# Per-head sums of squares as pairs of rounded products, with the keys' sums three tiles behind and all head scales beside the gate tiles

## What was changed

Each tile of squares is now split by ScalarE (a rounded copy, the high part) and GpSimd (square less high part, the low part), and two rounded products take the place of the fp32 one. The membership matrix is repeated eight times to 128 rounded columns, by GpSimd, once. The queries stay one tile behind and have one place for their parts; the keys are three tiles behind with four places, and the last three sums stand beside value tiles 0 to 2. The queries' sums stay in bank 3, the keys' move to bank 6. The keys' roots come three value tiles later (sum and root beside tile 3, inverse beside 4, parts beside 5 and 6). The first head scale moves from the last value tile to gate tile 0, and all eight stand beside gate tiles 0 to 6, two of them beside tile 5, with banks 6 and 7 for the second. One cut of index scores moves from value tile 1 to value tile 0.

```diff
--- before.py
+++ after.py
@@ -1287,33 +1287,48 @@
 class HeadSquares(Beside):
 
 
-    def __init__(self, k, name, x, member, bank_rows, sq, at, loads, behind=1):
-        self.k, self.x, self.member, self.to, self.sq, self.at, self.loads = k, x, member, bank_rows, sq, at, loads
-        self.behind, self.places = behind, 2 * behind
+
+    def __init__(self, k, name, x, member, bank, sq, high_to, low_to, at, member_made, behind=1):
+        self.k, self.x, self.member, self.bank, self.sq, self.at = k, x, member, bank, sq, at
+        self.high_to, self.low_to, self.member_made, self.behind = high_to, low_to, member_made, behind
+        self.places = len(high_to)
         self.squared, self.summed = k.sig(name + "_squared").take(MT), k.sig(name + "_summed").take(MT)
+        self.high, self.low = k.sig(name + "_square_high").take(MT), k.sig(name + "_square_low").take(MT)
 
     def act(self, act, n):
-        k = self.k
+        k, i = self.k, n % self.places
         act.wait_ge(k.sig("tile_steps").sem, self.at(n))
+        if n >= 2:
+            act.wait_ge(self.low.sem, self.low.at(n - 1))
+        k.nc.scalar.activation(self.sq[:, n % 2, :], self.x[:, n, :], ACT.Square).then_inc(self.squared.sem, 1)
         if n >= self.places:
             act.wait_ge(self.summed.sem, self.summed.at(n + 1 - self.places))
-        k.nc.scalar.activation(self.sq[:, n % self.places, :], self.x[:, n, :], ACT.Square).then_inc(self.squared.sem, 1)
+        act.wait_ge(self.squared.sem, self.squared.at(n + 1))
+        k.nc.scalar.activation(self.high_to[i], self.sq[:, n % 2, :], ACT.Copy).then_inc(self.high.sem, 1)
+
+    def pool(self, pool, n):
+        k, i = self.k, n % self.places
+        pool.wait_ge(self.high.sem, self.high.at(n + 1))
+        k.nc.gpsimd.tensor_tensor(self.low_to[i], self.sq[:, n % 2, :], self.high_to[i].bitcast(F32),
+                                  ALU.subtract).then_inc(self.low.sem, 1)
 
     def add(self, pe, m):
-        k = self.k
+        k, i = self.k, m % self.places
         if m == 0:
-            self.loads.wait(pe)
-        pe.wait_ge(self.squared.sem, self.squared.at(m + 1))
-        k.nc.tensor.matmul(self.to, self.member[:, m, :], self.sq[:, m % self.places, :], start=(m == 0),
-                           stop=(m == MT - 1)).then_inc(self.summed.sem, 1)
+            self.member_made(pe)
+        pe.wait_ge(self.high.sem, self.high.at(m + 1))
+        k.nc.tensor.matmul(self.bank, self.member[:, m, :], self.high_to[i], start=(m == 0), stop=False)
+        pe.wait_ge(self.low.sem, self.low.at(m + 1))
+        k.nc.tensor.matmul(self.bank, self.member[:, m, :], self.low_to[i], start=False, stop=(m == MT - 1)).then_inc(self.summed.sem, 1)
 
     def pe(self, pe, n):
         if n >= self.behind:
             self.add(pe, n - self.behind)
 
-    def rest(self, pe):
-        for m in range(MT - self.behind, MT):
-            self.add(pe, m)
+    def rest(self, pe, n):
+
+        if n < self.behind:
+            self.add(pe, MT - self.behind + n)
 
 
 class HeadRoots(Beside):
@@ -1326,14 +1341,13 @@
         self.var, self.std = k.sig("heads_var").take(1), k.sig("heads_std").take(1)
 
     def pe(self, pe, n):
-        if n == 0:
-            self.squares.rest(pe)
+        self.squares.rest(pe, n)
 
     def dve(self, dve, n):
         k, r = self.k, self.rows
         if n == self.after_sum:
             dve.wait_ge(self.squares.summed.sem, self.squares.summed.at(MT))
-            k.nc.vector.tensor_scalar(self.rs[r, 0, :], self.squares.to, 1.0 / HD, EPS, ALU.mult, ALU.add).then_inc(self.var.sem, 1)
+            k.nc.vector.tensor_scalar(self.rs[r, 0, :], self.squares.bank[r, :], 1.0 / HD, EPS, ALU.mult, ALU.add).then_inc(self.var.sem, 1)
         if n == self.invert:
             dve.wait_ge(self.std.sem, self.std.at(1))
             k.nc.vector.reciprocal(self.rs[:, 1, :], self.rs[:, 0, :]).then_inc(k.sig("heads_inv").sem, 1)
@@ -1358,29 +1372,38 @@
 class HeadScales(Beside):
 
 
-    def __init__(self, k, q, kk, parts, spread, gq, gk, ahead):
-        self.k, self.q, self.kk, self.parts, self.spread, self.gq, self.gk, self.ahead = k, q, kk, parts, spread, gq, gk, ahead
-        self.out, self.scaled = k.sig("heads_spread").take(2 * ahead[1]), k.sig("heads_scaled").take(2 * ahead[1])
+
+    def __init__(self, k, q, kk, parts, spread, gq, gk, places, free):
+        self.k, self.q, self.kk, self.parts, self.spread, self.gq, self.gk = k, q, kk, parts, spread, gq, gk
+        self.places, self.free = places, free
+        self.out, self.scaled = k.sig("heads_spread").take(2 * MT), k.sig("heads_scaled").take(2 * MT)
+
+    def bank(self, i, j):
+        return self.k.ps[4 + 2 * i + j]
 
     def pe(self, pe, n):
-        k, m = self.k, self.ahead[0].get(n)
-        if m is None:
-            return
-        if m == 0:
-            pe.wait_ge(k.sig("heads_inv_low").sem, 2)
-        i = m - self.ahead[2]
-        for j, r in ((0, slice(0, 48)), (1, slice(64, 112))):
-            pe.wait_ge(self.scaled.sem, self.scaled.at(2 * (i - 1) + j + 1))
-            k.nc.tensor.matmul(k.ps[4 + j], self.spread[r, m, :], self.parts[r, :], start=True, stop=True).then_inc(self.out.sem, 1)
+        k = self.k
+        for i, m in enumerate(self.places.get(n, ())):
+            if m == 0:
+                pe.wait_ge(k.sig("heads_inv_low").sem, 2)
+            if i == 1:
+                self.free(pe)
+            else:
+                pe.wait_ge(self.scaled.sem, self.scaled.at(2 * m))
+            for j, r in ((0, slice(0, 48)), (1, slice(64, 112))):
+                k.nc.tensor.matmul(self.bank(i, j), self.spread[r, m, :], self.parts[r, :], start=True, stop=True).then_inc(
+                    self.out.sem, 1)
 
     def dve(self, dve, n):
-        k, m = self.k, self.ahead[0].get(n)
-        if m is None:
-            return
-        i = m - self.ahead[2]
-        for j, (x, gain) in enumerate(((self.q, self.gq), (self.kk, self.gk))):
-            dve.wait_ge(self.out.sem, self.out.at(2 * i + j + 1))
-            k.nc.vector.scalar_tensor_tensor(x[:, m, :], x[:, m, :], gain, k.ps[4 + j], ALU.mult, ALU.mult).then_inc(self.scaled.sem, 1)
+        k = self.k
+        for i, m in enumerate(self.places.get(n, ())):
+            for j, (x, gain) in enumerate(((self.q, self.gq), (self.kk, self.gk))):
+                dve.wait_ge(self.out.sem, self.out.at(2 * m + j + 1))
+                k.nc.vector.scalar_tensor_tensor(x[:, m, :], x[:, m, :], gain, self.bank(i, j), ALU.mult, ALU.mult).then_inc(
+                    self.scaled.sem, 1)
+
+    def all_scaled(self, pe):
+        pe.wait_ge(self.scaled.sem, self.scaled.at(2 * MT))
 
 
 class ValueRows(Beside):
@@ -1403,6 +1426,9 @@
                                             k.ident[:, :])
             ins.then_inc(self.turned.sem, 1)
 
+    def all_kept(self, pe):
+        pe.wait_ge(self.kept.sem, self.kept.at(2 * QT))
+
     def act(self, act, n):
         k = self.k
         if n >= QT:
@@ -1452,12 +1478,17 @@
 class Gain(Stage):
 
 
-    def __init__(self, k, rs, gain, scaled, loads):
-        self.k, self.rs, self.gain, self.scaled, self.loads = k, rs, gain, scaled, loads
+    def __init__(self, k, rs, gain, scaled, loads, members):
+        self.k, self.rs, self.gain, self.scaled, self.loads, self.members = k, rs, gain, scaled, loads, members
         self.made = k.sig("gain_made").take(1)
 
     def on_pool(self, pool):
         self.k.nc.gpsimd.memset(self.rs[:, 0, :], 1.0).then_inc(self.made.sem, 1)
+        self.loads.wait(pool)
+        member, to = self.members
+        for j in range(P // NH):
+            ins = self.k.nc.gpsimd.tensor_copy(to[:, :, j * NH:(j + 1) * NH], member)
+        ins.then_inc(self.k.sig("member_made").sem, 1)
 
     def evicted(self, eng):
         self.loads.wait(eng)
@@ -2556,7 +2587,9 @@
             kT = self.sb(c2, "kT", [P, MT, 512])
             vt = self.sb(c2, "vt2", [P, QT, DM])
             mask = self.sb(c2, "mask", [P, QT, 512], F32R)
+            z_at = self.room_used
             zT = self.sb(c2, "zT", [P, MT, 512])
+            zR = self.place("zT_rounded", [P, MT, 512], F32R, z_at)
             self.ident_r = self.sb(c2, "ident_r", [P, P], F32R)
             with ExitStack() as c3:
                 ckv_at = self.room_used
@@ -2567,6 +2600,8 @@
                 small = self.sb(c3, "odd_small", [P, 10])
                 wit = self.sb(c3, "idx_weights", [P, QT, 4])
                 member = self.sb(c3, "member", [P, MT, NH])
+                members = self.place("members", [P, MT, P], F32R, self.o_at + 6 * 2048)
+                oR = self.place("squares_rounded", [P, 2, 512], F32R, self.o_at + 4 * 2048)
                 stat = self.sb(c3, "odd_stat", [P, 4, 3, 2])
                 latent_at = self.room_used
                 spread_in = qT[0:112, 0:2, :].rearrange("p a (b c) -> p (a b) c", b=4)
@@ -2579,7 +2614,7 @@
                 rs = self.xtmp[0:112]
```

(25 more changed lines are left out.)

## The computation

```python
def rmsnorm(x, g):
    xf = x.astype(jnp.float32)
    y = xf * lax.rsqrt(jnp.mean(xf * xf, axis=-1, keepdims=True) + EPS)
    return (y * g.astype(jnp.float32)).astype(x.dtype)

def odd_layer(x, g_norm, w_in, g_kv, w_uk, w_uv, g_q, g_k, w_out, rel_bias):
    xn = rmsnorm(x, g_norm)
    p = xn @ w_in
    q, ckv, qi, ki, wi, z = _split(p, ODD_SPLITS)
    hd = (bsz, s_len, C_HEADS, C_HEAD_DIM)          # 16 heads of 64
    q = rmsnorm(q.reshape(hd), g_q)
    ckv = rmsnorm(ckv, g_kv)                        # 256 wide
    k = rmsnorm((ckv @ w_uk).reshape(hd), g_k)
    v = (ckv @ w_uv).reshape(hd)
    ...
    return x + (out * jax.nn.silu(z)) @ w_out
```

## Baseline

| | |
|---|---|
| median of 3 runs | 2009.42 us (2007.65 to 2011.66) |
| profiled execution, own time | 2008.66 us |
| its span | 2006.9 us |
| TensorE busy | 1967.3 us, 98% of the span |
| VectorE busy | 1062.5 us, 53% |
| ScalarE busy | 769.5 us, 38% |
| GpSimd busy | 307.1 us, 15% |
| chain that ended last, by engine | TensorE 89%, VectorE 5%, ScalarE 3% |

### One profiled run, no edit

How to read it: one execution, slowest core, us unless ns; L and a number is a source line. 1 busy time by engine, 2 the same in 40 slices (tenths; PEclk the granted TensorE clock), 3 DMA queues, 4 the chain that set the end, 5 groups by cost and what they waited for, 6 DMA issues and landing times.

```text
span 2006.9 us, 25300 instructions
## 1 busy us (share of the span) xinstructions
PE 1967.3 (98%) x9736; PEld 1513.2 (75%) x9736; DVE 1062.5 (53%) x2013; ACT 769.5 (38%) x1399; POOL 307.1 (15%) x393
## 2 busy tenths in 40 slices
PE   8999999999999999999999999999999999999998
PEld 6877778888757568757888888877666788888886
DVE  3667644444589765485544443343588654444332
ACT  3343433433334554473322222232567432222222
POOL 0550000001000651051000000030155310000000
PEclk9999999999999999999999999999999999999999
DMA  7552324443322213212333333355100133333322
GB/s 174 152 165 67 102 88 147 137 147 92 89 63 78 70 44 94 88 50 82 94 93 94 93 93 90 97 156 176 43 2 2 43 96 94 95 94 95 95 87 71
DMA packets 316782, 187.15 MB, mean 93 GB/s; under 512 B 33519, under 2 KB 297199, under 8 KB 316406
## 3 DMA queue, kind: packets, MB, share of 16 engines
q1 hardware_dynamic: 310254, 168.62, 29.8%
q10 hardware_dynamic: 6408, 16.91, 2.2%
HBM read 183.27 MB, written 17.96 MB: 100 GB/s over the span
## 4 chain that ended last, share of the span: by engine, by line
PE 89%; DVE 5%; ACT 3%; issue 1%; DMA 1%; POOL 0%; ACTq 0%; DVEq 0%; SPq 0%
PE banks L278 23%; PE banks L280 22%; PE banks L279 22%; PE banks L1880 3%; PE banks L1849 3%; PE banks L1863 2%; PE banks L377 2%; PE banks L378 2%; PE banks L379 2%; PE banks L856 1%; PE banks L864 1%; PE banks L954 1%; DVE prob L1917 1%; DMA cmp_w<-in_b_cmp_w 1%; PE banks L1307 1%
## 5 line engine op out<-in xcount | busy, mean ns | idle before, releaser
L278 PE MATMUL banks<-xs,wlo 128*128 128x512 f32 x1336 | 539.5, 404 | 0.4 <-DVE wlo L2225 0.4
L280 PE MATMUL banks<-xs,whi 128*128 128x512 f32 x1336 | 528.7, 396 | 0.0
L279 PE MATMUL banks<-xs,whi 128*128 128x512 f32 x1336 | 528.6, 396 | 0.0
L2225 DVE TENSOR_TENSOR wlo<-raw,whi 128x1024 fp32r<-128x1024 f32 (+1 forms) x283 | 359.5, 1271 | 311.5 <-ACT whi L2216 311.2
L2216 ACT ACTIVATE whi<-raw 128x1024 fp32r<-128x1024 f32 (+1 forms) x283 | 293.5, 1039 | 230.5 <-PE banks L280 161.3
L278 PEld LDWEIGHTS banks<-xs,wlo 128*128 128x128 f32 x1336 | 251.3, 188 | 70.0 <-issue 10.6
L279 PEld LDWEIGHTS banks<-xs,whi 128*128 128x128 f32 x1336 | 251.4, 188 | 61.8 <-issue 3.3
L280 PEld LDWEIGHTS banks<-xs,whi 128*128 128x128 f32 x1336 | 251.2, 188 | 60.3
L483 POOL TENSOR_TENSOR squares<-squares,x_tmp 128x512 f32<-128x512 f32 x35 | 46.8, 1338 | 733.1 <-ACT x_tmp L475 733.1
L278 PE MATMUL banks<-a_hi,wlo 128*128 128x512 f32 x352 | 139.9, 398 | 0.0
L280 PE MATMUL banks<-a_hi,whi 128*128 128x512 f32 x352 | 139.5, 396 | 0.0
(11 more groups left out here) (370 smaller groups left out, 2859.2 us busy)
## 6 DMA issues: line engine op xcount, KB each, us to landing
raw<-in_ffn_w_gu SPq DMA_DIRECT2D x88, 512.0 KB, 3.8
raw<-in_e_w_in SPq DMA_DIRECT2D x56, 512.0 KB, 4.1
raw<-in_ffn_w_down SPq DMA_DIRECT2D x32, 512.0 KB, 4.1
s_skew<-s_bias ACTq DMA_DIRECT2D x6, 2560.0 KB
raw<-in_o_w_in SPq DMA_DIRECT2D x21, 512.0 KB, 4.1
raw<-in_e_w_out SPq DMA_DIRECT2D x16, 512.0 KB, 4.2
raw<-in_b_w_in SPq DMA_DIRECT2D x15, 512.0 KB, 4.1
raw<-in_ffn_w_down SPq DMA_DIRECT2D x16, 384.0 KB, 3.4
```

Of the source, the lines that this page charges most:

```text
L278: nc.tensor.matmul(out, k.wlo[:, chunk.slot, at, :], self.x_hi(kt), start=first, stop=False)
L279: nc.tensor.matmul(out, k.whi[:, chunk.slot, at, :], self.x_lo(kt), start=False, stop=False)
L280: ins = nc.tensor.matmul(out, k.whi[:, chunk.slot, at, :], self.x_hi(kt), start=False, stop=last)
L2225: self.nc.vector.tensor_tensor(self.wlo[:, chunk.slot, 0:chunk.blocks, :], self.raw[:, chunk.slot, 0:chunk.blocks, :], hi.bitcast(F32), AL ...
```

## Forecast, written ahead of the run

TensorE was taken to bound the kernel where the change acts, VectorE second. Savings of 11.3 us, 10.2 of them from products, less 1.5 us of returning waits, gave about -10 us: 1999.6 us, range 1996.5 to 2003.5.

## Timing with the edit

The kernel needs nearly the same time, 0.47% less.

The changed kernel takes 1998.6 us (median of 5 runs, 1997.88 to 1999.45) where the kernel before takes 2008.23 us (median of 5, 2006.66 to 2011.66): a ratio of 0.9953, 95% interval 0.9942 to 0.9964, or 9.6 us between the medians. The profiled execution took 1997.88 us, with a span of 1996.1 us.

The account below looks back on a forecast made before the run.

Parts of the forecast that it names:

- The price of the products: Heads' sums on TensorE: a rounded pair costs 0.47 us against 1.15 us for the fp32 product, saving 10.2 us in all.
- The wait for the inverse parts: Ahead of the first head scale: TensorE's 1.14 us wait goes, as that scale now stands behind a gate tile.
- The waits that come back: Key tiles: a faster TensorE runs into VectorE, whose cuts delay evictions; 1 to 2 us return as waits.
- The total: Whole kernel: net about -10 us, to 1999.6 us; faster by over 0.2% given 0.91.
- The way to the other side: Key tiles: GpSimd's subtractions take twice 1.34 us or slow VectorE, attention starts late, 2014 us; slower given 0.03.

## Review

### Why the prediction was right, and which of its steps missed

**Main cause.** The kernel is faster by 9.6 us, of which 8.1 us are found in the part from the latent scale's transposes to the attention, called the stretch here: 139.95 us before and 131.85 us after. It gets shorter because 16 fp32 products of the heads' sums, at 1.0 to 1.15 us of TensorE each, became 32 rounded ones at about 0.24 us each, and because the keys' sums moved to three tiles behind so that most of the parts are there in time. Neither half does it alone. With only the pairs, and sums, roots and scales beside the same tiles as before, the stretch takes 139.44 us (whole kernel: ratio 0.9998, 0.9989 to 1.0007); with fp32 products in the new places, 137.92 us (0.9988, 0.9979 to 0.9998); with both, 131.85 us (0.9953, 0.9942 to 0.9964). The sum of the two single effects is 2.5 us; 5.6 of the 8.1 us come only from having both. Pairs and new places for the scales, with the keys two behind, take 138.75 us. So it is the keys' places (third tile behind, last sums spread, roots later) that the pairs need, worth 6.9 us, and the scales' are worth 0.7 us.

**The price of the products: right.** The prediction took 0.69 us saved per isolated product, from the spacing of the neighbours and not from durations. In the query tiles, where no waits are in either kernel, that sum was four isolated products and three beside the index scores, 4 x 0.69 + 1.5 = 4.3 us; measured 4.15 us. The fp32 product's two instructions took 0.96 us from their start to the next product's (584.07 to 585.03), and about 0.19 us was lost in switching to it and back. By the Trainium skill, page "FP8 and Floating Point Precision", section "TensorE Precision Notes", a true fp32 product takes four passes through the array. Four spacings of 0.233 us, an estimate, would be 0.93 us, so the trace agrees.

**The wait for the inverse parts: right.** The prediction said that the 1.14 us ahead of the first head scale would go. No such wait is in the trace after; with the pairs in all old places it was 1.73 us.

**The waits that come back: mis-sized, and partly from another place.** This is the step that missed. The prediction set a chain of eviction, square, copy and subtraction of 3.5 us against "6 us of a query tile and three key tiles of about 1.9 us" and gave back 1 to 2 us, as waits for an eviction or for the last keys' low parts. Measured are 3.3 us of idle time (0.31, 0.86, 0.65, 0.59 and 0.85 us), and 4.6 us with the later starts around them: the key and value tiles took 31.02 us, and their 114 products at 0.232 us would take 26.4 us. Two things were missed:

- The last query tile is only one key tile ahead of its sum. A key tile is six products, 6 x 0.233 = 1.4 us, and the chain from the start of its eviction to its low part ran from 570.33 to 573.76 us, so 1.2 us of waits arise at that one place.
- The delay also passes through ScalarE. Its squares and copies of four key tiles and one square root stand ahead of the high part of the next weights, and VectorE splits these weights before it evicts the next key tiles. It sat idle 1.51 us for them, where the kernel before has 0.17 us:

```profile
583.84 1.55 DVE L2256 TENSOR_TENSOR wlo<-raw,whi 128x1024 fp32r<-128x1024 f32 x1 [1.51 <-ACT whi L2247]
```

Taking 3.8 us of index cuts off VectorE beside the last query tile left the stretch at 131.82 us, so these cuts, which the prediction would have as the cause of late evictions, are not it; and the 1.51 us idle ahead of the split say the same of the cuts that end before it. Moving that square root behind the weights' high part shortened the stretch by 0.95 us. Without GpSimd's subtraction the low parts' waits of 2.4 us went and the bank waits grew from 0.6 to 1.8 us, a net 0.8 us.

**Savings that the prediction left out.** The kernel before also waited 0.64 us for the first key's square, and this goes too. Its first head scale cost about 0.6 us at the last value tile (608.42 to 610.39 us is 1.97 us, less 1.14 us of wait and a step of 0.23 us); after the move the gate tiles take only 0.13 us more. With about 10.1 us for the products (4.15 us measured and 5.9 us as predicted), 1.14, 0.64 and about 0.5 us, less 4.6 us, an estimate comes to 7.8 us, near the 8.1 us measured.

**The total: right, and closer than its parts, which is partly luck.** 1999.6 us was predicted and 1998.6 us measured. The stretch alone gave 8.1 us where the prediction had about 10; of the other 1.5 us between the medians nothing is shown to come from the change. In the profiled pair 1.6 us is a DMA wait of the last layer, whose code is the same: it took 2.3 us before and 0.7 us after, and between 0.7 and 2.1 us in six variants of the changed kernel. The interval of the ratio, 7.2 to 11.6 us of 2008.23 us, holds the predicted saving as well as the measured one.

**The way to the other side: real, but small.** The prediction feared that GpSimd's subtractions would take twice 1.34 us or slow VectorE. They took 1.29 us, and they do slow it: the first step of the index scores took 1.22, 1.17 and 1.00 us in place of 0.35, 0.42 and 0.49 us while a subtraction ran. But this fell beside query tiles of 5.6 us, where VectorE had time, and that part of the kernel gave its full saving. One more case fell among the key tiles, ahead of the evictions that TensorE then waits for: the weights' split at 583.84 us took 1.55 us, and 1.23 us where the subtraction is left out.

Open: how much of the keys' 6.9 us belongs to the third tile behind, how much to spreading the last three sums and how much to the later roots; they were not run apart. Nor was the repeating of the membership matrix to 128 columns.

### What to carry to other kernels

- Price a product by the spacing of starts around it. Replacing an fp32 product by two rounded ones frees TensorE time, but only if the high and low parts are ready; the distance in tiles has to be worked out from the shortest tiles that lie between, here 1.4 us for one key tile, and across a change of stage too: the last query tile had one such tile between itself and its sum.
- Where a change shortens the work and lengthens its preparation, run each half alone. Here the halves gave 0.5 and 2.0 us, and together 8.1 us.
- In-order engines pass a delay on: work that stood on ScalarE ahead of the weights' high part came back as a bank wait of TensorE, by way of the weights' split and VectorE's evictions (moving one square root of 0.63 us and its wait of 0.70 us gave 0.95 us). Follow what each engine does next, not only its busy share.

### What the runs showed of the hardware

VectorE's tensor_scalar on the index scores was stopped by a GpSimd subtraction. The first line is GpSimd's, the second VectorE's, in the timelines of the changed kernel; the third is VectorE's where the subtraction is left out:

```profile
531.31 1.29 POOL L1312 TENSOR_TENSOR zT_rounded<-zT,zT_rounded 128x512 fp32r<-128x512 f32 x1 [5.07 <-ACT zT_rounded L1307]
```

```profile
531.54 1.22 DVE L1273 TENSOR_SCALAR idx_score<-zT,idx_weights 128x256 f32<-128x256 f32 x1 [1.98 <-ACT zT L1261]
```

```profile
532.38 0.35 DVE L1273 TENSOR_SCALAR idx_score<-zT,idx_weights 128x256 f32<-128x256 f32 x1 [1.98 <-ACT zT L1261]
```

Issued 0.23 us after GpSimd's operation (which ended at 532.60), it ended at 532.76, 0.16 us after it, where 0.35 us is its own time: it took 0.87 us longer, at an overlap of 1.06 us. The weights' split, a tensor_tensor with two inputs in SBUF, took 1.55 us instead of 1.22 us when it started 0.47 us before a subtraction's end. The Trainium skill, page "SBUF — State Buffer", section "Who interferes with whom", says that VectorE in a two-port mode, which tensor_scalar can enter, contends with GpSimd for a shared pair of ports, and so does a VectorE instruction with two SBUF inputs against a GpSimd instruction that reads SBUF. For the two-port modes it says that whoever issues first has the pair for its whole instruction and the other is fully blocked. The traces agree in who waits; in time each operation is longer by the overlap less 0.14 to 0.2 us.

TensorE's granted clock fell to about half, 0.52 from 585.50 to 588.80 us, in the kernel with pairs, new places for the scales and keys two behind, after waits of 1.00, 0.79, 1.38 and 0.85 us; with the pairs in all old places it stayed at 1.00 after nearly the same waits (1.02, 0.79, 1.35 and 0.85 us).
